# Norms placed among the first head's projections, new distances in the timetable, and query and key norms written by VectorE straight from PSUM

## The edit

There are three parts. The norm stage is gone as a stage: its pieces (LX load, NS square, NW and reciprocal root, NH scale, NT transpose, NE copy, ND store) are in the timetable, two blocks per unit of the first head, and NE writes them directly into the buffers `hO` and `hX` that the projections read. The later heads load from the scratch tensor as before. The reciprocal root of these norms moves from ACT to POOL. The barrier after the norms is gone, the first head's weights have two semaphores for their two halves, and the start of the other engines still waits for the constants. The distances in the timetable are new. And N1 on DVE now applies the norm and the gain at once, from PSUM to `qb`, `kb` and `knf`, where POOL did the second step (PQ) from an intermediate tile `nf`.

```diff
 def group_weight(i, g):
     if i < SAMP:
         return 0.54
-    return 0.07 if g % 3 == 2 else 1.2
+    return 0.2 if g % 3 == 2 else 1.7
...
-    put(-2.0, "LW", 0)
+    for b, lb in enumerate(A_ORDER):
+        n = (b + 1) // 2
+        late = 0.0 if lb < NOWN else 0.25
+        put(n - 3.0 + late, "LX", b)
+        put(n - 1.30 + late, "NS", b)
+        put(n - 1.15 + late, "NW", b)
+        put(n - 0.95 + late, "NH", b)
+        put(n - 0.75 + late, "NT", b)
+        put(n - 0.73 + late, "NE", b)
+        put(n - 0.55 + late, "ND", b)
+    put(-4.0, "LW", 0)
...
-        put(n + 0.45, "R1", n)
-        put(n + 0.52, "PW", n)
-        put(n + 0.58, "PR", n)
-        put(n + 0.62, "N1", n)
+        put(n + 0.50, "R1", n)
+        put(n + 0.57, "PW", n)
+        put(n + 0.74, "PR", n)
+        put(n + 0.80, "N1", n)
...
-        put(n + 0.72, "PQ", n)
-        put(n + 0.74, "KO", n)
-        put(n + 0.70, "EB", n)
-        put(n + 0.78, "G2", n)
-        put(n + 1.05, "TT", n)
-        put(n + 1.10, "TE", n)
+        put(n + 1.00, "KO", n)
+        put(n + 0.74, "EB", n)
+        put(n + 0.88, "G2", n)
+        put(n + 1.18, "TT", n)
+        put(n + 1.20, "TE", n)
...
             if h + 1 < NH:
-                put(n + 0.3, "LW", h + 1)
+                put(n + 0.95, "LW", h + 1)
-    lag = max(unit_no(0, i) + 1.3 - frac[k] ...
+    lag = max(unit_no(0, i) + 1.42 - frac[k] ...
-    put(-1.0, "LC", 0)
-    put(-1.0, "LC", 1)
+    put(0.3, "LC", 0)
+    put(0.6, "LC", 1)
...
-                put(t + 0.5 * w, "LC", 4 * h + g // 3 + 2)
+                put(t + 0.5 * w + 0.12, "LC", 4 * h + g // 3 + 2)
...
-                tail = max(te + 0.06, tail + 0.3)
+                tail = max(te + 0.06, tail + 0.35)
...
                 elif kind == "N1":
                     dve.wait_ge(s["rs"], n + 1)
                     if n > 1:
-                        dve.wait_ge(s["knf"], n - 1)
-                    dve.tensor_tensor(out=nf[n % 2]..., in0=view(pA, OQ, [[192, 2], [64, 2], [1, 64]]),
-                                      in1=..., op=ALU.mult).then_inc(s["n1"], 1)
+                        dve.wait_ge(s["tp"], TBANK[("TT", n - 2)] + 1)
+                        dve.wait_ge(s["d_ko%d" % (n % 2)], 16 * (n // 2))
+                    for m in range(2):
+                        dve.scalar_tensor_tensor(out=qb[n % 2][:, m * 64:(m + 1) * 64], in0=pA[...], scalar=rs6[...],
+                                                 in1=gains[:, :], op0=ALU.mult, op1=ALU.mult)
+                    if i < SAMP:
+                        dve.tensor_tensor(out=kb[n % 2][:, :]..., in0=view(pA, OK, [[64, 2], [1, 64]]),
+                                          in1=..., op=ALU.mult).then_inc(s["qkb"], 1)
+                    else:
+                        ...
+                    for m in range(2):
+                        ins = dve.scalar_tensor_tensor(out=knf[n % 2][:, m * 64:(m + 1) * 64], in0=pA[...], scalar=rs6[...],
+                                                       in1=gk[:, :], op0=ALU.mult, op1=ALU.mult)
+                    ins.then_inc(s["n1"], 1)
...
-                elif kind == "PQ":            # POOL: three instructions, nf -> qb, kb, knf
...
+                if kind == "NW":              # POOL
+                    pool.wait_ge(s["sqn"], n + 1)
+                    pool.tensor_scalar(out=st1[n % 3][:, 1:2], in0=st1[n % 3][:, 0:1], scalar1=1.0 / D, scalar2=EPS, ...)
+                    pool.wait_ge(s["v1"], n + 2)
+                    pool.tensor_tensor(out=st1[n % 3][:, 2:3], in0=st1[n % 3][:, 1:2], in1=mhalf[:, 0:1], op=ALU.pow)
...
+                elif kind == "NE" and A_ORDER[n] < NOWN:      # ACT; DVE does the same for hX
+                    u = (n + 1) // 2
+                    act.wait_ge(s["tp"], TBANK[("NT", n)] + 1)
+                    if u > 1:
+                        act.wait_ge(s["pb"], u - 1)
+                        act.wait_ge(s["d_so%d" % (u % 2)], 16 * (u // 2))
+                    act.activation(out=hO[u % 2]..., in_=pT, func=AF.Copy).then_inc(s["neo"], 1)
```

More of the change, by code:

```diff
@@ L76, in put @@
         rows.append((t, len(rows), piece))
-    put(-2.0, "LW", 0)
+    for b, lb in enumerate(A_ORDER):
[9 more added lines that the diff above has]
+    put(-4.0, "LW", 0)
     for n, (h, i) in enumerate(UNITS):
         prompt = i < SAMP
-        put(n - 1.5, "LHO", n)
-        if prompt:
-            put(n - 1.5, "LHX", n)
+        if h:
+            put(max(n - 1.5, 16.0), "LHO", n)
+            if prompt:
+                put(max(n - 1.5, 16.0), "LHX", n)
+        put(n - 1.5, "LR", n)
         for half in range(2):
@@ L89, in timetable @@
             put(n + 0.50 + 0.09 * half, "PB", n, half)
[L90 to L93, removed]
+        put(n + 0.22, "EA", n)
+        put(n + 0.26, "VO", n)
+        put(n + 0.34, "RA", n)
+        put(n + 0.36, "PV", n)
         if prompt:
-            put(n + 0.40, "EX", n)
-            put(n + 0.48, "RX", n)
-        put(n + 0.45, "R1", n)
-        put(n + 0.52, "PW", n)
-        put(n + 0.58, "PR", n)
-        put(n + 0.62, "N1", n)
-        if prompt:
-            put(n + 0.66, "N2", n)
-        put(n + 0.72, "PQ", n)
-        put(n + 0.74, "KO", n)
-        put(n + 0.70, "EB", n)
-        put(n + 0.78, "G2", n)
-        put(n + 1.05, "TT", n)
-        put(n + 1.10, "TE", n)
-        if not prompt:
[L110 to L116, removed]
+            put(n + 0.42, "EX", n)
+            put(n + 0.58, "RX", n)
+        put(n + 0.50, "R1", n)
+        put(n + 0.57, "PW", n)
+        put(n + 0.74, "PR", n)
+        put(n + 0.80, "N1", n)
+        if prompt:
+            put(n + 0.84, "N2", n)
+        put(n + 1.00, "KO", n)
[3 more added lines that the diff above has]
+        put(n + 1.20, "TE", n)
+        if not prompt:
+            put(n + 1.25, "KV4", n)
+            put(n + 1.30, "SX", n)
+            put(n + 1.40, "RS", n)
+        put(n + 1.38, "KV", n)
+        put(n + 1.43, "DR", n)
+        put(n + 1.62, "OR", n)
+        put(n + 1.68, "EO", n)
         if i == 15:
-            put(n + 1.40, "RP", n)
+            put(n + 1.60, "RP", n)
         if i == SAMP:
             put(n - 1.0, "LS", h)
-            put(n + 0.9, "SB", n)
+            put(n + 1.1, "SB", n)
             if h + 1 < NH:
-                put(n + 0.3, "LW", h + 1)
+                put(n + 0.95, "LW", h + 1)
     total = sum(group_weight(i, g) for i, g in HEAD_GROUPS)
@@ L130, in timetable @@
         at += group_weight(i, g)
-    lag = max(unit_no(0, i) + 1.3 - frac[k] for k, (i, g) in enumerate(HEAD_GROUPS) if g == 0)
+    lag = max(unit_no(0, i) + 1.42 - frac[k] for k, (i, g) in enumerate(HEAD_GROUPS) if g == 0)
     tstart = [17 * h + lag + frac[k] for h in range(NH) for k in range(NHG)] + [17 * NH + lag, 17 * NH + lag + 0.05, 17 * NH + lag + 0.1]
-    put(-1.0, "LC", 0)
-    put(-1.0, "LC", 1)
+    put(0.3, "LC", 0)
+    put(0.6, "LC", 1)
     for b4 in range(2):
         put(tstart[0] - 0.3 + 0.1 * b4, "KC", 0, 0, b4)
-        put(tstart[0] - 0.25 + 0.1 * b4, "KE", 0, 0, b4)
+        put(tstart[0] - 0.28 + 0.1 * b4, "KE", 0, 0, b4)
     tail = 0.0
@@ L161, in timetable @@
                 put(te, "OA", n)
-                tail = max(te + 0.06, tail + 0.3)
+                tail = max(te + 0.06, tail + 0.35)
                 put(tail, "D1", n)
[L164 to L172, removed]
+                put(tail + 0.07, "D2", n)
+                put(tail + 0.13, "D3", n)
+                put(tail + 0.20, "SQ2", n)
+                put(tail + 0.28, "R2", n)
+                put(tail + 0.34, "P2", n)
+                put(tail + 0.56, "D4", n)
+                put(tail + 0.66, "P4", n)
+                put(tail + 0.92, "MX", n)
+                put(tail + 0.94, "ME", n)
     return [p for _, _, p in sorted(rows)]
 PLAN = timetable()
-TBANK = {p: k for k, p in enumerate([p for p in PLAN if p[0] in ("TT", "KC", "MX")])}
+TBANK = {p: k for k, p in enumerate([p for p in PLAN if p[0] in ("TT", "KC", "MX", "NT")])}
 def bc_rows(dram_ap_1d_tensor, offset, n, nparts=128):
     return bass.AP(dram_ap_1d_tensor, offset, [[0, nparts], [1, n]])
-SEMS_A = ["a_sq", "a_ln", "a_rs", "a_hb", "a_tr", "a_hsA", "a_hsD", "a_id", "a_eps"]
-SEMS_B = ["lam1", "lam2", "lam3", "lam4", "gains", "ones", "pa", "px", "pb", "ea", "sqx", "ex", "eb", "ra", "rt", "rd1", "v6", "rs", "rot",
-          "n1", "n2", "vc", "qkb", "knf", "t2", "t3", "tp", "tcp", "kv4", "rk4", "sx", "sbs", "kv", "ret", "orp", "orb",
+SEMS_B = ["id", "sqn", "v1", "rsn", "hb", "neo", "nex", "lam1", "lam2", "lam3", "lam4", "gains", "ones", "pa", "px", "pb", "ea", "sqx", "ex", "eb", "ra", "rt", "rd1", "v6", "rs", "rot",
+          "n1", "n2", "vc", "qkb", "t2", "t3", "tp", "tcp", "kv4", "rk4", "sx", "sbs", "kv", "ret", "orp", "orb",
           "s", "e", "p", "oab", "rl", "e1", "rr", "oa", "sq2", "rd2", "v2", "rs2", "an", "rn", "m1", "t4", "mixb"]
@@ L191 @@
 SEMS_END = ["end_pe", "end_act", "end_dve", "end_pool", "end_sp"]
```

(97 more changed lines are left out.)

72 lines of the change are left out of this document (28 added, 44 removed), and 2 rows, old and new, of the table DMAS.

## The program it belongs to

```python
def mix_inputs(x, w_in, g_norm, g_qn, g_kn, pos):
    h = rmsnorm(x, g_norm)
    z = h @ w_in
    ...
    qa = rmsnorm(qa.reshape(B, T, A_HEADS, 2, A_DIM), g_qn)
    ka = rmsnorm(ka.reshape(B, T, A_HEADS, 2, A_DIM), g_kn)
    ...
# attention: two softmax maps per head over prompt keys, or over 2048 cached keys and the new ones
    a = p[:, :, 0] - lam * p[:, :, 1]
# outputs: x of prompt and sample, the normed keys ka, the values va, and the retention states
```

## Where the time went without the edit

| what | value |
|---|---|
| time, median of 3 runs | 3039.13 us (3039.02 to 3039.92) |
| the profiled execution: its time | 3036.64 us |
| its span on the slowest core | 3035.1 us (cores: 3018.5 to 3035.1) |
| busy: PE, DVE, ACT, POOL | 2317.0, 1298.3, 1254.7, 963.4 us |
| from 700 to 1200 us, busy: PE, DVE, ACT, POOL | 407.4, 245.2, 258.8, 213.6 us, granted clock 0.93 |
| from 200 to 300 us, busy: PE, DVE, ACT, POOL | 65.7, 31.5, 22.4, 34.3 us, granted clock 0.85 |

### Its profile

The page is one execution under the profiler, slowest core; times in us unless marked ns, Lnnn a source line. Parts: engine busy times, 40 slices in busy tenths (PEclk is TensorE's granted clock), DMA queues, the critical chain, the costliest instruction groups (busy, mean ns, idle before and its releaser), DMA issues.

```text
span 3035.1 us, 63130 instructions; the slowest of 8 cores (3018.5 to 3035.1 us)
## 1 busy us (share of the span) xinstructions
PE 2317.0 (76%) x16675; PEld 1336.3 (44%) x16675; DVE 1298.3 (43%) x4026; ACT 1254.7 (41%) x3326; POOL 963.4 (32%) x1785
## 2 busy tenths in 40 slices
PE   1226887788688688788788878868748998659996
PEld 1113554455455455455455545545524443324443
DVE  3313644544554454454454455445313344223343
ACT  4412554455365355355455546635622112231113
POOL 1133443434444344344343444434210000311002
PEclk9998999899899899889989989989978999779998
DMA  5586324523713713632542462241064443275451
GB/s 171 172 129 101 74 61 87 90 59 91 96 58 93 96 53 90 85 72 60 99 80 60 97 90 61 63 68 53 24 135 68 69 56 49 81 142 70 66 67 56
DMA packets 320835, 249.70 MB, mean 82 GB/s; under 512 B 156336, under 2 KB 256944, under 8 KB 320496
## 3 DMA queue, kind: packets, MB, share of 16 engines
q0 software_dynamic: 206128, 103.63, 26.5%
q1 hardware_dynamic: 114368, 142.04, 15.8%
HBM read 303.87 MB, written 36.70 MB: 112 GB/s over the span
## 4 chain that ended last, share of the span: by engine, by line
PE 58%; issue 11%; DVE 9%; DMA 7%; POOL 7%; ACT 6%; DVEq 1%; POOLq 0%; ACTq 0%; SPq 0%
PE psum L500 8%; PE psum L512 6%; PE psum L624 6%; PE psum L1092 6%; PE psum L594 5%; PE psum L1098 5%; PE psum L1114 5%; DMA Kc<-ck 4%; PE psum L521 3%; POOL rs L935 2%; PE psum L1130 2%; PE psum L1070 2%; PE psum L580 1%; DVE hb L455 1%; ACT PT L699 1%
## 5 line engine op out<-in xcount | busy, mean ns | idle before, releaser
L699 ACT ACTIVATE PT<-psum 128x512 bf16<-128x512 f32 x960 | 566.8, 603 | 555.8 <-PE psum L594 550.1
L624 PE MATMUL psum<-V,PT 128*128 128x129 bf16 x4352 | 441.2, 226 | 125.5 <-DVE oasb L835 110.7
L594 PE MATMUL psum<-QTz,KT 128*128 128x256 bf16 x2176 | 430.1, 280 | 68.8 <-ACT PT L699 67.9
L624 PEld LDWEIGHTS psum<-V,PT 128*128 128x128 bf16 x4352 | 324.7, 100 | 247.6 <-issue 161.8
L500 PE MATMUL psum<-W,hO 128*128 128x512 bf16 x1088 | 322.4, 424 | 53.5 <-DMA W<-w_in 43.2
L521 PE MATMUL psum<-W,hO 128*128 128x512 bf16 x1088 | 285.8, 387 | 0.0
L594 PEld LDWEIGHTS psum<-QTz,KT 128*128 128x128 bf16 x2176 | 174.6, 100 | 181.5 <-issue 106.5
L512 PE MATMUL psum<-W,hX 128*128 128x448 bf16 x1024 | 240.1, 358 | 0.0
L1200 ACT ACTIVATE sg<-psum 128x512 bf16<-128x512 f32 (+1 forms) x110 | 58.7, 533 | 417.0 <-PE psum L1092 417.0
L935 POOL TENSOR_TENSOR rs<-v,mhalf 128x6 f32<-128x6 f32 (+1 forms) x136 | 179.3, 1318 | 37.1 <-POOL v L930 36.8
L1092 PE MATMUL psum<-hT,Wg 128*128 128x512 bf16 (+1 forms) x880 | 182.9, 351 | 5.1 <-ACT hT L1180 3.1
(11 more groups left out here) (167 smaller groups left out, 4173.7 us busy)
## 6 DMA issues: line engine op xcount, KB each, us to landing
hO<-hT_scr SPq DMA_DIRECT2D x136, 256.0 KB, 2.7
hX<-hT_scr SPq DMA_DIRECT2D x128, 256.0 KB, 3.4
W<-w_in POOLq DMA_DIRECT2D x32, 512.0 KB, 13.7
Kc<-ck POOLq DMA_DIRECT2D x32, 512.0 KB, 8.4
Vc<-cv POOLq DMA_DIRECT2D x32, 512.0 KB, 11.0
rtb<-c_rt SPq DMA_DIRECT2D x136, 96.0 KB, 2.5
Wg<-w_g POOLq DMA_DIRECT2D x20, 512.0 KB, 5.7
Wu<-w_u POOLq DMA_DIRECT2D x20, 512.0 KB, 7.6
```

Source lines behind the costliest of these rows:

```text
L594: ins = pe.matmul(pS[k % 2][:, kb_ * 256:(kb_ + 1) * 256], lhsT=KT[h % 2][:, sl * 128:(sl + 1) * 128], rhs=Q[:, :, :].rearrange("p m q -> ...
L624: ins = pe.matmul(pOa[:, m * 129:(m + 1) * 129], lhsT=Pt[:, kb_ * 256 + m * 128: kb_ * 256 + (m + 1) * 128], rhs=V[h % 2][:, sl, 0:129], s ...
L699: act.activation(out=Pt[:, :], in_=Sk, func=AF.Exp, scale=0.125).then_inc(s["e"], 1)
```

## Forecast, written ahead of the run

It saw a serial norm start, then TensorE busiest, idling mostly for cache keys and the accumulator's copy. 3039 - 159 (start) + 45 (head 0) - 50 (keys) + 15 (DVE) = 2890 us, 8 in 10 between 2840 and 2945.

## On the chip

Change in run time: -4.9%.

The kernel after takes 2893.65 us (median of 4 runs) against 3039.07 us before: the ratio is 0.9512, 95% interval [0.9488, 0.9536], so 148 us less, at a predicted 2890 us.

The account below looks back on a forecast made before the run.

Parts of the forecast that it names:

- The first projection at about 42 us, 159 us saved: Start of the kernel: 10 us for first loads, constants 8.93 us, weights 16.89 us, some queueing; first matmul moves from 200.7 us.
- Head 0 longer by 45 us: Norms inside head 0: their transposes take 33.4 us of TensorE, and longer DVE, ACT and POOL queues add waits; +45 us.
- The new weights give the key loads more time, -50 us: Sample groups: cache quarters spread from 0.50 to 0.70 unit; half of some 98 us of key waits in eight heads gained.
- The direct writes cost 15 us: N1 on DVE: five instructions replace one, 0.7 us more in each of 136 units; only delay to the accumulator's copy counts.
- The forecast 0.22 us for a short instruction: Norm writes from PSUM on DVE: each of five instructions about 0.22 us, against one of 425 ns.
- DVE is busy only half the time: Reason given for counting only +15 us of about 95 us of added DVE work.
- GpSimd's dropped instructions are off the path, worth nothing: POOL's three dropped instructions: the projections do not wait for them, so no term in the sum.
- the two large terms at the start: First projection earlier, -159 us, and norms inside head 0, +45 us.
- a forecast of -35 us: The later terms together: cache key waits, -50 us, and direct writes on DVE, +15 us.

## Afterwards

### Why the prediction was right in its sum, and where it was not

The main cause of the measured outcome, 148 us less, is that the norms no longer stand ahead of attention as a stage. With the stage kept and everything else as in the new kernel, the run took 3014.7 us against 2893.7 us, 118 us more by the ratios (0.9899 and 0.9512). The whole change gave 148 us. The two other parts together gave only some 31 us, as the small difference of larger terms. Terms below are those of the forecast sum 3039 - 159 + 45 - 50 + 15 = 2890 us.

- **The first projection at about 42 us, 159 us saved: right.** It came at 39.1 us instead of 200.7 us, 161.6 us earlier. Inside the term one size was off, and a part of the change that the sum left out made up for it. The last part of the first weights took 28.75 us and not 16.89 us; cache quarters were loaded beside it in both kernels, token blocks only in the new one. The whole weights were there at 52.5 us, 10 us later than the forecast 42 us. But the two halves now have a semaphore each, so the projection could start on the first half at 39.1 us, and its second half stood until 52.6 us.
- **Head 0 longer by 45 us: right as a total.** From its first projection to its end it went from 246.5 to 293.1 us, +46.6 us. Its parts were sized less well. The 264 transposes of the norms took 22.1 us of TensorE, not 33.4 us, because a transpose lasted 232 ns in the mean among other matmuls where it had lasted 307 ns in the stage. The norms' own price is higher than the term: with the stage kept, head 0 took only 233.8 us, so 59.3 us are theirs, and the other two parts took 12.7 us off. That is core 3, which started late in that run; in the mean of the eight cores it is 54 us and 9 us.
- **The new weights give the key loads more time, -50 us: wrong, in sign and mechanism.** This is the step of the prediction that failed. The waits for cache keys rose from 106.9 to 141.4 us, and with the old weights alone they were 113.1 us and the kernel took 2825.5 us, 65 us less. I had taken the spacing of a head's four cache quarters (0.50 to 0.70 unit) for the time that a load has. It is not. The third and the fourth quarter are loaded only when the buffer of the quarter two before is free, and they are read at once, so TensorE stands for the whole transfer (issued at 654.75 us, 8.31 us long, read at 663.30 us) and for all that delays the issue. In the new kernel GpSimd, which issues these loads, was still at a root or another piece when the buffer came free, at all 16 of them; the issue came 2.04 us behind it in the mean, and 0.62 us in the kernel before. That is 23 of the 34.5 us, and transfers longer by 0.5 us in the mean are 8 more. Putting back alone the 0.12 unit (1.7 us) by which the new timetable issues the loads later brought the 2.04 us to 0.56 us, took 19.5 us off these waits and made the kernel 25 us faster. The distance from issue to use in the timetable does not order the waits: 0.122 unit before (106.9 us), 0.045 after (141.4 us), 0.002 with the old weights (113.1 us).
- **The direct writes cost 15 us: right in sign and in DVE's time, wrong in price.** I had put 0.7 us more DVE per unit; the timelines show 0.98 us in place of 0.33 us, so 0.65 us. But this added 43 us to the kernel before, and taking it out of the kernel after gave 29 us back. (The forecast 0.22 us for a short instruction came from one that reads SBUF, 216 ns. From PSUM one lasts 275 to 278 ns, but five of them overlap and start 0.20 us apart.) The argument "DVE is busy only half the time" was the mistake. Each engine works its queue in order, and what stands behind N1 is the copy of the accumulator, which the next PV matmuls need. Four unneeded short instructions behind N1 (the step that norms queries and keys), with the projection bank already free, cost 36 us by themselves and raised the wait for the copy from 53.2 to 71.4 us, half of that price. In the new kernel the writes also keep the projection bank (30.4 us of waits for their last instruction), and N1 waits once in head 0, 2.9 us, for a key store that took 22.91 us.
- **The longer gap between sums, root and N1: not in the prediction.** It pays for the wrong terms. Before, DVE stood at N1 for GpSimd's root in 135 of 136 units, 220.0 us; the root alone lasts 1.32 us. With the sums R1 0.30 unit ahead of N1 instead of 0.17 the wait was 66.8 us in 38 units, and TensorE's wait for the copy fell from 110.7 to 58.6 us in the prompts' units, while in the samples' it rose from 14.1 to 30.6 us. Put back alone, the old gap cost 63 us, with 205.2 us of DVE waits and 94.7 us of waits for the copy in the prompts' units. The row was in front of me: 57.5 us of idle time at N1, ended by the root, and I read it as idle time of an engine that is not the bottleneck. The Trainium skill, in "PSUM — Partial Sum Buffer", section "Engine vs sequencer instructions", says that the queues of ScalarE, VectorE and GpSimd are strictly first in, first out. By that rule a wait at N1 is a wait of all that follows, and the runs agree: with DVE's wait up from 66.8 to 205.2 us, TensorE's wait for the copy behind it went from 58.6 to 94.7 us.
- **GpSimd's dropped instructions are off the path, worth nothing: right for the projections, not quite for the cache keys.** With the gain step back on GpSimd, and the five short instructions gone from DVE with it, the kernel was 29 us faster, not slower. But that run's cache loads were issued 2.57 us behind the freeing of their buffer in the mean, and not 2.04 us, and the wait for cache keys in heads 1 to 7 rose from 124.4 to 138.8 us. What GpSimd's three instructions cost alone was not run.

So 2890 us met 2893.65 us because the two large terms at the start were sized well as totals, and by luck in the rest: a forecast of -35 us met a measured -32 us in heads 1 to 7 and behind them by other means. By the runs the direct writes are +43 us on the kernel before, and all new distances then -73 us (ratio 1.014 to 0.9899). Among these are a gap that pays, and weights, a later half (what follows N1 in a unit, and the lag of the scores) and a load offset that each cost. By the traces TensorE's waits in heads 1 to 7 fell by 38 us for the accumulator's copy and by 12 us at the scores, and rose by 35 us for cache keys and by 23.5 us for the projection bank, and its matmuls took 20 us less.

What stays open: undone one at a time from the kernel after, the gap is worth +63 us, the weights -65 us, the later half -47 us, the load offset -25 us. These do not add up to the -73 us of all distances together, so they act on each other. One way may be that the weights and the lag both shift where the scores of a unit fall in its projections; this was not shown. Which shift the later half's 47 us come from was not isolated, and the distances of the unit's tail and of its first copies were not tried alone. The granted clock moved with these runs, from 0.913 (old gap) to 0.930 (old later half) on single cores, so some of each difference is matmul time and not waits; what moves the clock stays open.

### What to carry to other kernels

When each engine works a fixed list in order, ask of every wait what stands behind it in that engine's queue, also on an engine that is half idle: the cheapest gain here was a wider gap before a wait for another engine's result, and short instructions ahead of a copy that TensorE needed cost about a third to a half of their own time on an engine that was idle more than half of it. For a load, work out from the diff what has to happen before it can be issued and what its issuing engine does at that moment, not how far apart the loads are. And when a total comes out as forecast, take the parts apart before believing the reasons: here two of them had the wrong sign or size, and undoing single parts of the change would have made it faster by 25 to 65 us.

### What the runs showed of the hardware that I had not expected

- A DVE instruction from PSUM takes nearly the same for 64 columns (275 to 278 ns) as for 128 (281 ns), and 425 ns for 256. Five of the short ones took 0.98 us from the start of the first to the start of what follows, and the single one of 256 columns 0.33 us. The Trainium skill, in "VectorE: DVE Perf Modes", section "The TRN2 errata — SBUF-src ops pay a fixed extra latency per instruction", gives 120 cycles plus one per column at 0.96 GHz for a source in PSUM. By it 64 columns would be an estimated 192 ns; the measured 275 ns decides.
- A 64 KB store of the key output took 22.9 us to land while the second head's weights, a cache quarter and token blocks were being loaded (from 69.4 us on); the median over the kernel was 1.9 us.
- The last of the four 512 KB loads of the first weights took 28.75 us in the chain against 16.89 us before. The loads beside it are the likely reason, but no run isolates them.
- 0.90 us of DVE work per unit whose result nobody reads made the kernel 36 us slower at a DVE that was busy 45% of the time without it.
